# Half-width triangular solve, 64x64 last level and re-ordered gate steps in a hybrid FoX / gated-DeltaNet encoder layer

## What was changed

The solve of level n only changes those columns of `U` whose index has bit n set ("odd" halves of the column blocks). The change runs `az_pe`, `az_dve`, `uz_pe` and `uz_dve` on these 64 columns alone: `odd(U[:, j, :], n)` reads them as runs of 2^n elements, every second run. Their products stand as 64 columns each in PSUM and in `Zc`; the masks `lv[n]` shrink to 64 columns (a constant load of 448 columns less). Level 6 uses only a quarter of each tile: 64-wide weights, 64 partitions of output, a plain copy in place of the mask, and 64x64 transposes in `t_turn_pe` and `t_turn_act`. The number of matmuls and the 128x128 weights of levels 1 to 5 stay.

ScalarE copies the gate rows (`gate_rows_act`, ahead of its tick 0). VectorE's `gates_dve` moves into tick 0 between `conv_dve` and `silu_dve`, and its second part becomes `gate_logs_dve` behind `silu_dve`. On TensorE alone tick 1 moves from behind piece 3 to behind piece 4 (`pe_tick_at`); tick 2 stays behind piece 5.

```diff
@@ -141,12 +141,13 @@
 ROWS = [P, P, OWN]
 X_ORDER = (2, 0, 1)
 ENTRY_BANKS = 6
+PE_LATE = 4
 G_GATES = 1


 LAYOUT = {}
 NC = 0
-for _name, _width in (("id", P), ("lp", P), ("up", P), ("ls", P), ("us", P), ("lv", LEVELS * P),
+for _name, _width in (("id", P), ("lp", P), ("up", P), ("ls", P), ("us", P), ("lv", P + (LEVELS - 2) * HALF),
                       ("strict", 2 * P), ("strict_s", P), ("head", H), ("ms", NQ), ("own", 2 * NQ), ("mt", 2 * NQ),
                       ("mneg", NQ), ("hneg", H), ("sm", NQ), ("fold", 96), ("fm", KV + P), ("halo", 1)):
     LAYOUT[_name] = (NC, _width)
@@ -172,10 +173,10 @@
     put("ls", (row <= col) & same)
     put("us", (row > col) & same)
     levels = []
-    for n in range(LEVELS):
+    for n in range(LEVELS - 1):
         s = 1 << n
         below = (row // (2 * s) == col // (2 * s)) & (row // s % 2 == 1) & (col // s % 2 == 0)
-        levels.append(below if n == 0 else below.T)
+        levels.append(below if n == 0 else below.T[:, i // s % 2 == 1])
     put("lv", np.concatenate(levels, 1))
     strict = np.where(col < row, 0, BIG)
     put("strict", np.concatenate([np.zeros((P, P)), strict], 1))
@@ -318,6 +319,7 @@
         ev_late = carve(region_a, (2 * H + 1) * P, 2, CW)
         lnw = carve(region_z, 0, 3, NQ)
         Z = carve(region_z, 0, 2 * H + 1, P)
+        Zc = carve(region_z, 0, 2 * H + 1, HALF)
         A10T = carve(region_z, 0, H, P)
         osq = carve(region_z, 0, H, HD)[0:NQ]
         osq_fox = carve(region_z, 0, PAIRS, HD)[0:PQ]
@@ -349,7 +351,7 @@
             at, width = LAYOUT[name]
             return cn[rows, at:at + width][:, part]
         ident = const("id")
-        lv = [const("lv", slice(n * P, (n + 1) * P)) for n in range(LEVELS)]
+        lv = [const("lv", slice(0, P))] + [const("lv", slice(P + n * HALF, P + (n + 1) * HALF)) for n in range(LEVELS - 2)]
         G = sums[:, 0:2 * H + 1]

         def tiles(ap, n):
@@ -690,10 +692,6 @@
             V = nc.vector
             dve.wait_ge(sem("small_in"), 16 * 7)
             dve.wait_ge(sem("consts_in"), 16 * 2)
-            dve.wait_ge(sem("gates_ps"), 1)
-            V.tensor_copy(gate_rows[:, 0:PROMPT], bank[4][0:48, 0:PROMPT])
-            V.tensor_copy(tiles(gate_rows[:, PROMPT:], H), bank[4][0:48, PROMPT:KV].unsqueeze(1).broadcast_to([48, H, NS]))\
-                .then_inc(sem("gate_rows"), 1)
             dve.wait_ge(sem("gates_ps"), 2)
             turned_gates = tiles(bank[5][:, 0:144], 3)
             dve_link(dve, V.tensor_tensor(gate, turned_gates[:, :, 0:24], gbias[:].unsqueeze(1).broadcast_to([P, 3, 24]),
@@ -703,6 +701,9 @@
             dve_link(dve, V.tensor_scalar(gate[:, :, 0:8], gate[:, :, 0:8], -1.0, None, ALU.mult))
             V.scalar_tensor_tensor(out=mag, in0=gate[:, :, 0:16], scalar=-1.0, in1=gate[:, :, 0:16], op0=ALU.mult,
                                    op1=ALU.max).then_inc(sem("mag"), 1)
+
+        def gate_logs_dve(dve):
+            V = nc.vector
             dve.wait_ge(sem("lnmag"), 1)
             dve_link(dve, V.scalar_tensor_tensor(out=soft, in0=gate[:, :, 0:16], scalar=0.0, in1=mag,
                                                  op0=ALU.max, op1=ALU.add))
@@ -722,6 +723,13 @@
             dve_link(dve, V.tensor_scalar(beta[:], beta[:], 1.0, 0.5, ALU.add, ALU.mult))
             dve_link(dve, V.tensor_tensor(beta_s, beta[:, 2, :], const("head"), ALU.mult))
             dve_link(dve, V.tensor_reduce(beta[:, 2, 0:1], beta_s, AX, ALU.add))
+
+        def gate_rows_act(act):
+
+            act.wait_ge(sem("gates_ps"), 1)
+            nc.scalar.activation(gate_rows[:, 0:PROMPT], bank[4][0:48, 0:PROMPT], ACT.Copy)
+            nc.scalar.activation(tiles(gate_rows[:, PROMPT:], H), bank[4][0:48, PROMPT:KV].unsqueeze(1).broadcast_to([48, H, NS]),
+                                 ACT.Copy).then_inc(sem("gate_rows"), 1)

         def gates_act(act):
             act.wait_ge(sem("small_in"), 16 * 7)
@@ -979,6 +987,17 @@
         def before_level(n):
             return sum(NGROUP[1:n])

+        def odd(x, n):
+
+            return x.rearrange("p (b e c) -> p b e c", e=2, c=1 << n)[:, :, 1, :]
+
+        def reach(n):
+
+            return slice(0, HALF if n == LEVELS - 1 else P)
+
+        def halves(b, m):
+            return tiles(bank[b][:, 0:m * HALF], m)
+
         def az_pe(pe, n):
             if n == 1:
                 pe.wait_ge(sem("u_first"), H + 1)
@@ -987,15 +1006,20 @@
                 if n > 1:
                     pe.wait_ge(sem("u_ready"), before_level(n - 1) + g + 1)
                 for m, j in enumerate(range(at.start, at.stop)):
-                    last = nc.tensor.matmul(bank[2 + g][:, m * P:(m + 1) * P], a_tile(j), U[:, j, :], start=True, stop=True)
+                    last = nc.tensor.matmul(bank[2 + g][reach(n), m * HALF:(m + 1) * HALF], a_tile(j)[:, reach(n)], odd(U[:, j, :], n),
+                                            start=True, stop=True)
                 last.then_inc(sem("z_ps"), 1)

         def az_dve(dve, n):
             for g, at in groups(n):
                 dve.wait_ge(sem("z_ps"), before_level(n) + g + 1)
                 m = at.stop - at.start
-                nc.vector.tensor_tensor(Z[:, at, :], tiles(bank[2 + g][:, 0:m * P], m),
-                                        lv[n].unsqueeze(1).broadcast_to([P, m, P]), ALU.mult).then_inc(sem("z_ready"), 1)
+                if n == LEVELS - 1:
+                    ins = nc.vector.tensor_copy(Zc[0:HALF, at, :], halves(2 + g, m)[0:HALF])
+                else:
+                    ins = nc.vector.tensor_tensor(Zc[:, at, :], halves(2 + g, m), lv[n].unsqueeze(1).broadcast_to([P, m, HALF]),
+                                                  ALU.mult)
+                ins.then_inc(sem("z_ready"), 1)

         def uz_pe(pe, n):
             if n == LEVELS - 1:
@@ -1003,7 +1027,8 @@
             for g, at in groups(n):
                 pe.wait_ge(sem("z_ready"), before_level(n) + g + 1)
                 for m, j in enumerate(range(at.start, at.stop)):
-                    last = nc.tensor.matmul(bank[2 + g][:, m * P:(m + 1) * P], T[:, j, :], Z[:, j, :], start=True, stop=True)
+                    last = nc.tensor.matmul(bank[2 + g][reach(n), m * HALF:(m + 1) * HALF], T[reach(n), j, reach(n)],
+                                            Zc[reach(n), j, :], start=True, stop=True)
                 last.then_inc(sem("uz_ps"), 1)

         def uz_dve(dve, n):
@@ -1011,7 +1036,8 @@
             for g, at in groups(n):
                 dve.wait_ge(sem("uz_ps"), before_level(n) + g + 1)
                 m = at.stop - at.start
-                ins = V.tensor_tensor(U[:, at, :], U[:, at, :], tiles(bank[2 + g][:, 0:m * P], m), ALU.subtract)
+                to = odd(U[reach(n), at, :].rearrange("p j c -> p (j c)"), n)
+                ins = V.tensor_tensor(to, to, bank[2 + g][reach(n), 0:m * HALF].rearrange("p (b c) -> p b c", c=1 << n), ALU.subtract)
                 if n < DVE_LEVELS and not (g == H // 2 and n == SAMPLE_LEVELS - 1):
                     dve_link(dve, ins)
                     ins = V.transpose(T[:, at, :], U[:, at, :])
@@ -1023,12 +1049,13 @@
             if g >= 1:
                 pe.wait_ge(sem("t_copied"), g)
             for m in range(4):
-                last = nc.tensor.transpose(bank[6][:, m * P:(m + 1) * P], U[:, 4 * g + m, :], ident)
+                last = nc.tensor.transpose(bank[6][0:HALF, m * HALF:(m + 1) * HALF], U[0:HALF, 4 * g + m, 0:HALF],
+                                           ident[0:HALF, 0:HALF])
             last.then_inc(sem("t_turned"), 1)

         def t_turn_act(act, g):
             act.wait_ge(sem("t_turned"), g + 1)
-            nc.scalar.activation(T[:, 4 * g:4 * g + 4, :], tiles(bank[6][:, :], 4), ACT.Copy).then_inc(sem("t_copied"), 1)
+            nc.scalar.activation(T[0:HALF, 4 * g:4 * g + 4, 0:HALF], halves(6, 4)[0:HALF], ACT.Copy).then_inc(sem("t_copied"), 1)


         def ks0_pe(pe):
@@ -1513,6 +1540,10 @@
             dve.wait_ge(sem("hst_zero"), min(TILES * j * 2 * HALF // PW + 1, HST_SLOTS))
             stationary_dve(dve, hst, slice(TILES * j, TILES * (j + 1)), ffn_t[:, 2], "h_ready")

+
+        def pe_tick_at(g):
+
+            return {PE_LATE - 1: None, PE_LATE: tick_at(PE_LATE - 1)}.get(g, tick_at(g))

         def tick_at(g):

@@ -1626,8 +1657,8 @@
                         pv_pe(pe, (at - 3) // 2)
                 for g in range(PIECES):
                     kv_piece(pe, g) if PIECE_OF[g][0] else own_piece(pe, g)
-                    if tick_at(g) is not None:
-                        tick(tick_at(g))
+                    if pe_tick_at(g) is not None:
+                        tick(pe_tick_at(g))
                     if g == G_GATES:
                         gates_pe(pe)
                     attend(g - G_FOX)
@@ -1685,6 +1716,8 @@
                         ffn_act(act, b)
                     if g in TILE_END:
                         evac_tile_act(act, TILE_END[g])
+                    if g == G_GATES:
```

(7 more changed lines are left out.)

## The program it belongs to

```python
gcum = jnp.cumsum(gc, axis=-1)
kb = kc * bc[..., None]
a = jnp.where(strict, jnp.einsum('nbhid,nbhjd->nbhij', kb, kc) * decay, 0.0)
ia = a + jnp.eye(lc, dtype=jnp.float32)
u = lax.linalg.triangular_solve(ia, vc * bc[..., None], left_side=True, lower=True, unit_diagonal=True)
w = lax.linalg.triangular_solve(ia, kb * jnp.exp(gcum)[..., None], left_side=True, lower=True, unit_diagonal=True)
```

## Baseline

| | |
|---|---|
| time, median of 3 runs | 889.64 us (888.32 to 891.05) |
| time of the profiled execution | 889.59 us |
| its span on the slowest core (core 6) | 887.8 us |
| spans of the eight cores | 881.0 to 887.8 us |
| TensorE busy, share of the span | 765.0 us, 86% |
| VectorE busy | 679.8 us, 77% |
| ScalarE busy | 502.2 us, 57% |
| moved by DMA | 224.27 MB |

### Its profile

The page is one execution under the profiler, slowest core; times in us unless marked ns, Lnnn a source line. Parts: engine busy times, 40 slices in busy tenths (PEclk is TensorE's granted clock), DMA queues, the critical chain, the costliest instruction groups (busy, mean ns, idle before and its releaser), DMA issues.

```text
span 887.8 us, 11214 instructions; the slowest of 8 cores (881.0 to 887.8 us)
## 1 busy us (share of the span) xinstructions
PE 765.0 (86%) x4226; PEld 616.0 (69%) x4226; DVE 679.8 (77%) x933; ACT 502.2 (57%) x694; POOL 37.3 (4%) x61
## 2 busy tenths in 40 slices
PE   0889999999998998989886999888888798787875
PEld 0579999999988997867665666655455565455543
DVE  6667788876895437574898999987788787777776
ACT  0545554442334345445675788876676676666662
POOL 1030010100000003200000000000000000000000
PEclk9989999999999999899898899999999998997998
DMA  8224544453554445997999999999999999999991
GB/s 261 90 92 143 177 147 142 136 183 110 190 159 138 140 144 169 329 326 272 307 336 347 311 337 347 321 342 346 325 344 342 326 344 340 325 347 341 330 354 45
DMA packets 48279, 224.27 MB, mean 253 GB/s; under 512 B 5725, under 2 KB 6525, under 8 KB 35629
## 3 DMA queue, kind: packets, MB, share of 16 engines
q1 hardware_dynamic: 46721, 218.51, 73.6%
q0 software_dynamic: 1504, 5.04, 1.8%
HBM read 219.78 MB, written 3.76 MB: 252 GB/s over the span
## 4 chain that ended last, share of the span: by engine, by line
PE 40%; DMA 32%; DVE 23%; ACT 4%; issue 2%; SPq 0%; ACTq 0%; DVEq 0%
PE bank L424 22%; DVE w_lo L402 15%; DMA region_ext<-in_w 11%; DMA region_vn<-in_w 9%; DMA region_x<-in_w 6%; PE bank L455 5%; ACT w_hi L395 3%; DMA raw<-in_w 3%; DMA over_xs<-in_w 2%; PE bank L622 2%; PE bank L990 1%; PE bank L1006 1%; DVE region_t L1017 1%; DVE region_x L1014 1%; DVE region_vn L654 1%
## 5 line engine op out<-in xcount | busy, mean ns | idle before, releaser
L402 DVE TENSOR_TENSOR w_lo<-raw,w_hi 128x1024 fp32r<-128x1024 f32 x134 | 161.6, 1225 | 98.4 <-ACT w_hi L395 97.9
L455 PE MATMUL bank<-w_hi,xst 128*128 128x512 f32 x448 | 199.3, 445 | 32.1 <-DVE w_lo L402 26.6
L395 ACT ACTIVATE w_hi<-raw 128x1024 fp32r<-128x1024 f32 x134 | 139.3, 1053 | 128.2 <-PE bank L424 68.6
L424 PE MATMUL bank<-xs,w_hi 128*128 128x272 f32 x1024 | 202.8, 297 | 0.6 <-ACT region_x L1565 0.6
L455 PE MATMUL bank<-w_lo,xst 128*128 128x512 f32 x448 | 183.6, 410 | 0.0
L424 PEld LDWEIGHTS bank<-xs,w_hi 128*128 128x128 f32 x1024 | 165.1, 193 | 1.5 <-ACT region_x L1565 0.8
L455 PEld LDWEIGHTS bank<-w_hi,xst 128*128 128x128 f32 x448 | 88.5, 198 | 91.9 <-DVE w_lo L402 60.6
L424 PE MATMUL bank<-xs,w_lo 128*128 128x272 f32 x512 | 150.2, 293 | 0.0
L455 PE MATMUL bank<-w_hi,xs 128*128 128x512 f32 x240 | 108.2, 451 | 23.4 <-DVE w_lo L402 21.4
L455 PE MATMUL bank<-w_lo,xs 128*128 128x512 f32 x240 | 100.3, 418 | 0.0
L424 PEld LDWEIGHTS bank<-xs,w_lo 128*128 128x128 f32 x512 | 98.5, 192 | 0.0
(11 more groups left out here) (353 smaller groups left out, 989.5 us busy)
## 6 DMA issues: line engine op xcount, KB each, us to landing
raw<-in_w SPq DMA_DIRECT2D x104, 512.0 KB, 4.2
region_ext<-in_w SPq DMA_DIRECT2D x28, 1024.0 KB, 23.8
over_xs<-in_w SPq DMA_DIRECT2D x30, 512.0 KB, 17.9
raw<-in_w SPq DMA_DIRECT2D x15, 1024.0 KB, 21.9
region_t<-in_w SPq DMA_DIRECT2D x15, 1024.0 KB, 22.8
region_vn<-in_w SPq DMA_DIRECT2D x14, 1024.0 KB, 26.0
region_x<-in_w SPq DMA_DIRECT2D x13, 1024.0 KB, 27.2
over_xs<-in_w SPq DMA_DIRECT2D x9, 1024.0 KB, 14.8
```

Of the source, the lines that this page charges most:

```text
L395: nc.scalar.activation(w_hi[:, g % SPLIT, :], slots[SLOT[g]], ACT.Copy).then_inc(sem("w_high"), 1)
L402: nc.vector.tensor_tensor(w_lo[:, g % SPLIT, :], slots[SLOT[g]], w_hi[:, g % SPLIT, :], ALU.subtract)\
L424: last = nc.tensor.matmul(bank[tile % 2][:, 0:KV], w[:, g % SPLIT, c], x[:, k, :], start=(k == 0 and j == 0), stop=(k == KD - 1 and j == 2))
L455: last = nc.tensor.matmul(bank[b % 2][:, :], rows[:, k, :], w[:, g % SPLIT, c], start=(k == 0 and w is w_hi), stop=(g == LAST_PIECE[b] and ...
```

## Measured

Faster: a run takes 0.81% less time than it did.

The time fell from 890.2 us (median of 4 runs, 888.3 to 891.1) to 882.0 (4 runs, 880.8 to 884.6): ratio 0.9919, 95% interval 0.9905 to 0.9932. In a second comparison, on another chip, it was 892.8 to 884.6, ratio 0.9904 (0.9880 to 0.9928). So 8.2 us are gained where 11.7 were forecast. The direction and the wide range held; the time lies 1 us above the forecast's own range of 874 to 881. A few executions of some kernels took 2 to 5% longer, with a lower clock on one die or both; the ratios leave these out and the medians do not (e12's 887.3 us would be 886.3).

A forecast was written before the change was run, and what follows sets the result against it. TensorE was taken to bound the first stretch to 350 us, transfers the rest. Terms 4.3 - 0.2 + 0 + 2.5 + 3.5 + 1.6 = 11.7 us off 889.6 gave 877.9 us, own range 874 to 881, wide range 868 to 885.

The forecast's parts named there:

- gates, with the key stall: At the gates: ScalarE's copies shorten TensorE's stall, 4.3 us gained on the slowest core, less 0.2 for waiting on the keys.
- matmuls of levels 1 to 5: TensorE, levels 1 to 5: weights, not columns, set the pace, so halved columns gain 0 us.
- excess of `az_pe`, and `az_pe` of level 6: `az_pe` of levels 4 and 5 no longer held up by VectorE, 2.5 us; level 6's faster under 64-wide weights, 1.8.
- transposes and the two pieces behind: Level 6: smaller transposes and ScalarE copies gain 1.6 us; the two pieces behind stay at full pace.
- `uz_pe` of level 6 and up to `v0_pe`: TensorE, level 6: 64-wide weights make the records of `uz_pe` shorter, 1.7 us gained.
- The stall charged behind the sums at 0.2: TensorE at tick 2: with one piece fewer as cover, it waits for the keys; cost 0.2 us, bounds 0 and 1.
- Rival 1: Matmuls of levels 1 to 5 halve with their columns, to 57 ns: 12.6 us more gained, 865.3 us; chance 0.10.
- rival 4: TensorE reads odd runs of 2 to 32 elements at a price: slower, 915 us at four times; chance 0.06.
- the 2.5: Levels 4 and 5: VectorE's level shrinks to 10.0 us, under TensorE's 10.8, so `az_pe`'s excess of 2.5 us goes.
- rival 2: At the gates: the clock falls behind the short stall too, 1.3 to 2.5 us back, 879.2 to 880.4; chance 0.12.
- A microsecond before the load is a microsecond at the end: Transfer stage behind the first `over_xs` load: stays 540.4 us long, so all time saved ahead reaches the end.
- Rival 3: The transfers behind the first stretch absorb the gain, since DMA bounds 518 us; half lost, 883.7 us; chance 0.08.

The follow-up runs named there:

- e12: The changed kernel with 128-wide weights again in `az_pe` of level 6, the transposes still 64 wide; 887.3 us, ratio 0.9937.
- e2: The kernel before with only the gate part of the change, the solve as before; 889.7 us, ratio 0.9967.
- e5: The kernel before, unchanged, run again on another chip for a trace beside the changed kernels; 893.0 us, ratio 0.9995.
- e9: The changed kernel with the gate sums again behind piece 3, ScalarE still copying the gate rows; 883.9 us, ratio 0.9901.
- e8: The changed kernel with `az_pe` of levels 1 to 5 again over all 128 columns under the same weights; 885.4 us, ratio 0.9908.
- e6: The changed kernel, unchanged, run beside the kernel before on another chip; 884.6 us, ratio 0.9904.
- e7: Second run of the changed kernel with level 6's transposes in two banks, without waits for ScalarE, beside the changed kernel itself; 880.4 us, ratio 0.9864.
- e1: The changed kernel with level 6's transposes eight to each of two banks, so none waits for ScalarE's copies; 881.7 us, ratio 0.9881.
- e4: The changed kernel with three idle 128x128 matmuls ahead of each of the three waits in level 6's transposes; 883.3 us, ratio 0.9897.
- e10: The changed kernel with VectorE copying the gate rows again, the sums still behind piece 4; 885.95 us, ratio 0.9927.

## Review

### Why the prediction was off, step by step

Each term, as forecast and as measured on the slowest core of each trace (core 6 before, core 5 after) and on the mean core:

| term | forecast | slowest core | mean core |
|---|---|---|---|
| start of the gate matmuls | 0 | 0.3 | 0.1 |
| gates, with the key stall | 4.3 - 0.2 | 5.6 | 3.6 |
| matmuls of levels 1 to 5 | 0 | 0 | 0 |
| excess of `az_pe`, and `az_pe` of level 6 | 2.5 + 1.8 | 3.4 | 4.3 |
| transposes and the two pieces behind | 1.6 | -0.1 | 0.6 |
| `uz_pe` of level 6 and up to `v0_pe` | 1.7 | 1.3 | 0.4 |
| ahead of the load, sum | 11.7 | 10.5 | 9.1 |
| from the load to the end | 0 | -2.8 | 0.7 |
| span | 11.7 | 7.7 | 9.8 |

**Gates: mechanism and prices by core right, the term too large.** ScalarE took 0.378 and 0.258 us for its two copies (forecast 0.36 each), the wait became 0.63 (0.75), and a core that had stood for 4 us gained 5.6, which is the forecast's own 5.8 - 0.2 for core 6. The sum took 4.3, capped by core 4, since that would be the slowest next; core 4 itself gained 14.35 + 130.40 - 141.96 = 2.8, as forecast. But in time the gates alone brought 2.8 us (e2). The sum took the stalls of one trace as belonging to their cores; three cores stood 4 us in that trace and one in e5, and the mean core's gain is 3.6 us against the one and 2.4 against the other. The stall charged behind the sums at 0.2 measured 0.3: from the sums to level 1 it is 130.39 us before and 127.67 after, with one piece of 3.02 less in it. It is there in both orders of the sums, whose move gained nothing (e9).

**Levels 1 to 5: zero, right** (e8). Rival 1, halved records, is refuted, and rival 4 with it: odd runs of 2 elements run at 109 ns like the rest, at least up to the weights' pace.

**VectorE: the 2.5 right on five cores, with a thinner cover than worked out.** By groups, VectorE of core 1 in the changed kernel, 180 to 262 us:

```profile
L1040 DVE TENSOR_TENSOR region_x<-region_x,bank 128x256 f32<-128x256 f32 x20 | 7.7, 396 | 0.0
L1020 DVE TENSOR_TENSOR region_z<-bank,cn 128x256 f32<-128x256 f32 x20 | 7.2, 417 | 0.3
```

The subtraction of 256 columns takes 0.40 us (forecast 0.31). A level on VectorE is then 4.5 + (4 x 0.42 + 0.2) + 4 x (0.40 + 0.02 + 0.71) = 10.9 us, not 10.0, beside TensorE's 10.8: no room. Core 1 gained the whole (3.49 and 3.51 us against core 6's 4.71 and 4.95: 2.7), core 5, where VectorE came late, 1.7 (3.86 and 4.10); cores 0 and 3 lie between (4.00 and 3.76 in level 5).

**Level 6: the step that failed.** The products went to 63 ns a record, not 57: 1.6 and 1.5 us where 3.5 in all were forecast. The transposes themselves, from start to start on TensorE, fell from 4.57 us (core 6) to 3.17 (core 5), 1.4 of the forecast's 1.6. But the prediction let the two pieces behind them stay at full pace, and they did not: from their start to `uz_pe` core 5 took 3.41 us, core 6 before 1.92, and core 1, which kept its clock, 2.04. That ate all of the 1.4. On the mean core everything from the transposes to `v0_pe` brought 1.1 us of the forecast's 3.3. A core that keeps its clock before and after gains 2.8 (16.12 to 13.36), so the clock took 1.7 and the sizes 0.5. "Against" rival 2 it read that the clock holds behind three short waits. That row is of core 6, one of the six cores where it held. The mechanism of rival 2 was right and its place wrong: behind the 0.63 us at the gates the clock held on every core; at the transposes, where TensorE works for 0.4 us and stands for 0.56, three times over, it fell on seven. The Trainium skill tells of the same kind of thing in "TensorE: Matmul & The Clock Gate", section "A second HAM failure mode: psum-queue depth-cycling": short idles between groups of matmuls, in which the clock swings between its two levels. This trace agrees: no single wait is over 0.6 us, and the clock is 0.50 behind them on core 3.

**A microsecond before the load is a microsecond at the end: right on the mean, with a spread that the prediction did not see.** The 540.4 us of cores 4 and 6 agreed by chance. In the same trace core 3 took 538.1 and core 2 took 541.6; the other trace of the same kernel spans 538 to 544. The metric takes the latest of eight, and in the first trace after the change that was a core with 543.2. That is no loss of the change, though: over the runs that the ratios use, on the chip of e5 to e8, the mean core's span fell by 8.1 us from the kernel before to e6, and the time by 8.2. Rival 3 (absorbed by the transfers) would have given a number close to the result, yet it is not the cause: over the kernels of the table the stage does not lengthen with an earlier load. Over the kernels of that chip the load moved by 8.6 (e6) and 11.6 us (e7), the times by 8.2 and 12.4.

So the largest of the things that made 8.2 out of 11.7, the clock at the transposes, is shown by experiments (e1, e4). The smaller gain at the gates is measured in e2, and the longer stage behind the load on one core is seen as spread; how long a core stands at the gates, and what sets its stage within those 10 us, was not tried.

The best version is that of e1: the change, with the transposes of level 6 in two banks. It takes 880.4 us where the changed kernel takes 884.6 and the kernel before 892.8 on the same chip, and TensorE of its core 1 does not stand once between 200 us and `v0_pe`.

### What to carry to other kernels

When an engine's work is narrowed, ask what becomes of the waits between it: shorter work with the same number of waits can cost the clock of what follows. A spare bank brought the load 4.2 us ahead here, where the narrowing of level 6 had brought 2.8, and even useless matmuls in the waits kept the clock. Read a clock or a stall on all cores before calling it safe, because what holds on six of eight in one trace may fail on others in the next, and the metric takes the slowest. Where short float32 matmuls follow each other, each under its own 128-wide weights, halve the weights' width, not the columns.

### What the runs showed of the hardware

The same stall can cost two prices: 2.2 us at the gates cost 1.6 us on five cores of e10 and 3.1 on two, by whether the granted clock fell. Behind three waits of 0.56 us between groups of four 64-wide transposes the clock was at 0.50 for 8 us or more on some cores (core 3 after), and with matmuls put into the waits it stayed at 1.00 on all eight (e4). Records of 64 and 128 columns under 128-wide weights take 109 ns alike, under 64-wide weights 63.
